# Branch B's value products, two heads at a time between the column halves of TensorE

### Which function is being tuned?

```python
def stick_breaking_attention(q, k, v, q_gain, k_gain):
    ...
        z = jnp.einsum('bqhd,bshd->bhqs', qb, k).astype(jnp.float32) * scale
        log_beta = jax.nn.log_sigmoid(z)
        log_keep = jnp.where(strict, jax.nn.log_sigmoid(-z), 0.0)
        later = lax.cumsum(log_keep, axis=3, reverse=True) - log_keep
        a = jnp.where(strict, jnp.exp(log_beta + later), 0.0).astype(v.dtype)
        return jnp.einsum('bhqs,bshd->bqhd', a, v)
```

### What was edited?

The value products of a head leave the end of turn it (head it-2). In the odd turns 3, 5, 7 and 9 the values of heads it-3 and it-2 are issued together, behind the scores of head it and ahead of the output product. Within the pair the four source tiles go in order, and for each tile first the even head and then the odd one, so that successive products write opposite halves of the partitions of bank 6.

```diff
+            def values_of_pair(h0):
+
+                pe.wait_ge(s["a_exp"], h0 + 2)
+                if h0 == 0:
+                    pe.wait_ge(s["proj_out"], NJ)
+                else:
+                    pe.wait_ge(s["yb_out"], h0 // 2)
+                for st in range(TT):
+                    for h in (h0, h0 + 1):
+                        r = HD * (h % 2)
+                        mm = pe.matmul(bank(6, T - P * st, P * st, r, r + HD), vb[:, st, HD * h:HD * (h + 1)],
+                                       beta[h % 3][:, B_OFF[st]:B_OFF[st] + T - P * st],
+                                       start=(st == 0), stop=(st == TT - 1), skip_group_check=True)
+                        if st == TT - 1:
+                            mm.then_inc(s["yb_done"], 1)
+
             for it in range(HB + 2):
...
+                if it >= 3 and it % 2 == 1:
+                    values_of_pair(it - 3)
                 if 1 <= it <= HB:
                     out_product(it - 1)
...
                 if it < HB:
                     gate_product(it)
-                if it >= 2:
-                    h = it - 2
-                    pe.wait_ge(s["a_exp"], h + 1)
-                    if h == 0:
-                        pe.wait_ge(s["proj_out"], NJ)
-                    if h % 2 == 0 and h >= 2:
-                        pe.wait_ge(s["yb_out"], h // 2)
-                    r = HD * (h % 2)
-                    for st in range(TT):
-                        mm = pe.matmul(bank(6, T - P * st, P * st, r, r + HD), vb[:, st, HD * h:HD * (h + 1)],
-                                       beta[h % 3][:, B_OFF[st]:B_OFF[st] + T - P * st],
-                                       start=(st == 0), stop=(st == TT - 1), skip_group_check=True)
-                    mm.then_inc(s["yb_done"], 1)
```

### What does the profiler show before the change?

One profiled execution on the slowest core, in us unless ns is written; L12 is line 12 of the kernel. 1 busy time (PEld: TensorE's weight loads), 2 busy tenths in 40 slices (PEclk: granted clock), 3 DMA queues, 4 the chain that ended last, 5 costly groups with the idle time before them and its releaser, 6 DMA issues.

```text
span 2039.7 us, 17878 instructions
## 1 busy us (share of the span) xinstructions
PE 1670.9 (82%) x5626; PEld 946.5 (46%) x5626; DVE 1443.5 (71%) x3353; ACT 579.5 (28%) x1272; POOL 632.1 (31%) x542
## 2 busy tenths in 40 slices
PE   4999989999998898999888867777877676667676
PEld 3533446667786565556555523334433222222222
DVE  5353642668328788887778899878777878887876
ACT  2111114664224253442211223222222222222221
POOL 0000001110003433334333545444444544445441
PEclk8999998999999999999899978878898988888888
DMA  9633020221449999999999999999999999999995
GB/s 375 250 131 118 7 88 10 77 93 57 163 177 372 385 419 419 401 398 406 406 420 420 419 417 405 421 419 419 420 420 421 420 419 420 420 419 419 420 419 228
DMA packets 89183, 659.79 MB, mean 323 GB/s; under 512 B 9968, under 2 KB 10240, under 8 KB 15488
## 3 DMA queue, kind: packets, MB, share of 16 engines
q0 software_dynamic: 73728, 536.90, 63.9%
q1 hardware_dynamic: 14768, 120.75, 15.0%
q10 hardware_dynamic: 592, 0.98, 0.1%
HBM read 655.52 MB, written 2.82 MB: 323 GB/s over the span
## 4 chain that ended last, share of the span: by engine, by line
PE 41%; DMA 34%; DVE 12%; issue 7%; ACT 4%; POOL 2%; SPq 0%; DVEq 0%; POOLq 0%; PEldq 0%; ACTq 0%
DMA sb<-uv_table,sb 33%; PE ps L1121 11%; PE ps L663 6%; PE ps L665 4%; PE ps L770 3%; PE ps L984 3%; DVE sb L2071 2%; DVE sb L2095 2%; POOL sb L2238 2%; PE ps L1023 2%; PE ps L1028 2%; PE ps L784 1%; PE ps L949 1%; DMA sb<-w_mod 1%; PE ps L1047 1%
## 5 line engine op out<-in xcount | busy, mean ns | idle before, releaser
L1121 PE MATMUL ps<-sb 128*128 128x512 f32 x1424 | 774.1, 689 | 273.0 <-ACT sb L1515 269.3
L2238 POOL DMA_INDIRECT sb<-uv_table,sb x512 | 605.1, 1182 | 870.9 <-PE ps L1121 657.4
L2071 DVE CUSTOM_DVE_ANT_0 sb<-sb 128x1024 f32<-128x1024 f32 x512 | 625.2, 1221 | 248.1 <-DMA sb<-uv_table,sb 240.1
L1121 PEld LDWEIGHTS ps<-sb 128*128 128x128 f32 x1424 | 292.3, 217 | 695.2 <-ACT sb L1515 392.0
L1515 ACT ACTIVATE sb<-sb 128x128 f32<-128x128 f32 x356 | 132.0, 397 | 607.1 <-DVE sb L2080 602.1
L2095 DVE SCALAR_TENSOR_TENSOR sb<-sb 128x512 f32<-128x512 f32 x304 | 214.7, 748 | 2.2
L1504 ACT ACTIVATE sb<-sb 128x2 f32<-128x2 f32 x256 | 51.7, 202 | 396.3 <-DVE sb L2071 396.2
L2200 POOL TENSOR_TENSOR sb<-sb 128x128 f32<-128x128 f32 x8 | 13.1, 1636 | 422.8 <-DVE sb L1776 422.8
L663 PE MATMUL ps<-sb 128*128 128x512 f32 (+1 forms) x304 | 125.2, 563 | 0.1
L984 PE MATMUL ps<-sb 128*128 128x256 f32 (+1 forms) x576 | 117.8, 359 | 0.3 <-issue 0.3
L984 PEld LDWEIGHTS ps<-sb 128*128 128x128 f32 x576 | 100.5, 197 | 30.8 <-issue 20.4
(11 more groups left out here) (281 smaller groups left out, 1776.7 us busy)
## 6 DMA issues: line engine op xcount, KB each, us to landing
sb<-w_mod SPq DMA_DIRECT2D x11, 2048.0 KB, 9.6
sb<-w_pq SPq DMA_DIRECT2D x18, 1152.0 KB
sb<-w_merge SPq DMA_DIRECT2D x24, 768.0 KB
sb<-w_proj SPq DMA_DIRECT2D x8, 2048.0 KB, 8.9
sb<-w_merge SPq DMA_DIRECT2D x6, 2304.0 KB, 9.0
sb<-w_out SPq DMA_DIRECT2D x8, 1024.0 KB, 10.5
sb<-uv_table,sb POOLq DMA_INDIRECT x512, 27.7
sb<-w_merge SPq DMA_DIRECT2D x3, 1536.0 KB, 6.5
```

What stands on the lines that cost most here:

```text
L1121: mm = pe.matmul(bank(2 * (t % 2) + f), dgw[m % NDG], row_v(n)[:, T * f:T * (f + 1)], start=(i == 0), stop=(i == PH * PK - 2))
L2071: dve.tensor_tensor_reduce(out=row_u(n), in0=row_u(n), in1=n2_tm(u // PH), scale=1.0, scalar=0.0, op0=ALU.mult, op1=ALU.add, accum_out=dot ...
L2238: pool.indirect_dma_start(out=ring[PLACE[n]], out_offset=None, in_=uv_table, in_offset=bass.IndirectOffsetOnAxis(ap=experts[u % 4][:, i:i ...
```

### How long did it take before?

| | before |
|---|---|
| median of 3 runs | 2040.77 us (2039.7 to 2041.16) |
| span of the profiled execution | 2039.7 us |
| lowest of the 3 runs, the time that agrees with that span | 2039.7 us |
| mean granted TensorE clock | 0.910 |
| TensorE (PE) busy, whole span | 1670.9 us, 82% |
| VectorE (DVE) busy | 1443.5 us, 71% |
| ScalarE (ACT) busy | 579.5 us, 28% |
| 342 to 460 us: PE, DVE, ACT busy | 114.82, 73.16, 76.66 of 118 us |
| 342 to 460 us: granted TensorE clock | 1.00 |

### Did it help?

New time over old: 1.0031, so close to no change.

The changed kernel takes 2047.8 us (median of 5), the kernel before 2041.16 us (median of 5). The ratio is 1.0031, 95% interval 1.0019 to 1.0043: slower by 0.3%. Measured again beside other kernels it took 2049.26 us against 2041.84 us, ratio 1.0038 (1.0024 to 1.0053).

What follows compares the result with a forecast made beforehand. After the third turn a closed ScalarE and VectorE loop of 14.14 us a turn was taken to set branch B's pace, with TensorE almost full. Terms: -1.7 + 0.3 = -1.4 us, giving 2039.3 us, range 2035.5 to 2045.5.

Steps and rivals of the forecast that it cites:

- the first product moved away lets the fourth turn begin up to 1.7 us earlier: Branch B's first turns: taking head 0's values (2.30 us) from ahead of head 3's scores starts turn four 1.7 us earlier.
- two heads alternating between column halves overlap: Pairs in branch B: both column halves run at the same time, so a pair takes some 2.4 us.
- The row it was inferred from: [rows 3]: alternating products, 64 matmuls of 128 columns over 64 rows in 2.03 us, 0.25 ns a column against 0.9.
- the odd turn then needs 2.4 + 9.35 + 2.36 = 14.1 us of TensorE: Branch B's odd turns: pair 2.4, output product through gate product 9.35, next scores 2.36; just fits the 14.14 us loop.
- the gain is passed on: After branch B: later stages were expected to pass on the net -1.4 us.
- the last pair costs at most 0.3 us more than one head: End of branch B: the last pair starts when the last exponential ends, adding at most 0.3 us.
- the strongest way to a slower kernel: Branch B: halves not overlapping with 128 rows, pair 4.6 us, +5 to 6 us, 2046.5 us; slower by over 0.2%: 0.19.

### Why was the prediction wrong?

The main cause of the measured outcome is TensorE's clock. The change makes each pair of value products wait for the exponential of its second head. TensorE stands idle for 2.6 to 3.4 us ahead of three of the four pairs, the granted clock falls from 1.00 to 0.50, and a pair that takes 2.38 us at full clock (so the first one did) takes 4.5 us. At 2.4 GHz for 1.00, 0.50 is the lower of the two levels, 1.2 GHz. The stage of branch B grew from 131.03 to 137.77 us. With nothing changed but extra matmuls put into that idle time, all four pairs took 2.38 us at 1.00 and the stage 131.28 us: filling the gaps gave back 6.49 us of the 6.74. The same holds up to the first gather from memory, some 280 us behind the start of the stage: it came 6.65 us later with the change and 0.17 us later with the gaps filled.

In whole time, a kernel with the output product moved ahead of the pair and the rest of the gap filled took 2041.3 us (ratio to before 0.9998, interval 0.9988 to 1.0007), and the changed kernel, beside the same runs of before, 2049.26 us (1.0038, 1.0024 to 1.0053). The Trainium skill, "TensorE: Matmul & The Clock Gate", Part 1 (the HAM clock gate), names the same two levels, half rate when idle and full rate when busy, and says that K, the granted share, took only these two values in three measured kernels; the trace agrees with 0.50 and 1.00 in whole stretches, and 0.77 or 0.83 stand where a stretch contains both: the fall inside the idle time, the return inside the product behind the pair.

Point by point:

- *That the first product moved away lets the fourth turn begin up to 1.7 us earlier.* Right. ScalarE began that turn at 375.03 us before and at 373.18 after, 1.85 us earlier, or 1.80 from the start of the stage (337.03 and 336.98).
- *That two heads alternating between column halves overlap, also over 128 rows, and a pair takes some 2.4 us.* Right as a mechanism: 2.38 us at full clock, against 3.94 with the same pair issued head after head, and 2.30 for a single head before. The row it was inferred from, 0.25 ns a column against 0.9, shows a factor of 3.6, which is more than the two halves gave here: 4.60 us against 2.38 is 1.9. The Trainium skill, "TensorEngine Tiling (Array Packing)", Theoretical Speedup, gives up to 2x for a dimension of 64 or less; 4.60 us, two single heads of 2.30, against 2.38 agrees with that.
- *That the pair may start only when the second exponential ends, and that the odd turn then needs 2.4 + 9.35 + 2.36 = 14.1 us of TensorE and just fits.* This is the step that failed: the 2.4 us for the pair, taken together with a wait ahead of it that was priced at nothing. The wait itself was foreseen rightly, and at full clock the turn did fit. But the durations in the sum had been measured at full clock, in turns in which TensorE was never idle for more than 0.71 us at a time. The even turns, which now have no value product, let TensorE arrive early: it finished the scores of turn 5 at 398.7 us and waited until 402.11. The first term became 4.53 us and the output product behind it 2.30 instead of 1.93. The trace before held the warning, 13 us behind the last head: a gate product behind 2.78 us of idle time took 5.41 us at a mean clock of 0.68, and the same 16 matmuls in the branch, without such a gap, 3.62 to 3.69.
- *That the gain is passed on.* Wrong too, even at full clock. With the gaps filled the stage took 0.25 us more than before, not 1.4 less. In turn 8 the output product of TensorE waits for a tanh of the gate product of turn 7, and this gate product now stands behind a whole pair: VectorE's last addition began 111.79 us behind the start of turn 0's gate product in the filled kernel (449.70, 337.91) and 112.39 us behind it before (449.42, 337.03). Of the 1.80 us won in turn 3 only 0.60 are left there, and the last pair takes more than that.
- *That the last pair costs at most 0.3 us more than one head.* Mis-sized. Even at full clock VectorE's next step, which waits for head 6, now starts only at the pair's end, since both heads end together (before it started at 453.14, inside the last head's product); ScalarE went on 3.73 us after the pair's start in the filled kernel (452.55 to 456.28) against 3.01 us before (452.26 to 455.27), +0.7. At half clock it was 5.89 us (455.96 to 461.85), +2.9.
- *That the strongest way to a slower kernel is halves that do not overlap, 2046.5 us.* The number was near, the mechanism was not what happened. Its sum is also low: three odd turns late by 1.7 to 2.2 us and 2.3 at the end, less the gain of 1.7, are 5.7 to 7.2 us and not 5 to 6. A kernel that has that mechanism was run (gaps filled, no alternation): four pairs of 3.9 us at clock 1.00, 2048.08 us. In time it can't be told from the change, 2047.8 us (1.0032, 1.0019 to 1.0044, against 1.0031, 1.0019 to 1.0043); in the trace it can, by the first pair and the clock.

What stays open is part of the whole time. With the gaps filled and nothing moved the kernel took 2044.9 us, 2.7 us more than before (ratio 1.0017, 1.0007 to 1.0027), though it reached the first gather only 0.17 us later. From the first gather to the end, single profiled executions of these kernels took 1424.4 to 1430.3 us, in no order that follows the pairs, and this kernel's was 3.7 us longer there than the one before. Why, no run shows. Executions of the kernel before differ among themselves by 7.5 us (2037.92 to 2045.39). With the output product ahead the kernel is 1.92 us longer in the stage and equal in the median; 1.1 us of that came back ahead of the first gather, where the product behind the 2.78 us of idle time ran at full clock in this execution.

### What carries over to other kernels?

When a change gathers work of TensorE behind a wait, add up the idle time that it opens ahead of that work as well, and do not price what follows such a gap with durations from a stretch that had none: behind gaps of 2.6 to 3.4 us the same pair took 4.5 us instead of 2.38. Look in the old trace for a product that already stands behind a gap and compare it with its like. A gap can be shortened with a product that depends on nothing new: moving the output product ahead of the pair took the time from 2047.8 back to 2042.26 us with no work added, though two of the four pairs still took 4.07 us. And look at the granted clock of the few microseconds in question: over 118 us the mean said 0.92, over the pair it said 0.50.

### What did the hardware show that was not expected?

- Equal gaps, unequal clocks: the first gate product of branch C stood behind the same 2.78 or 2.79 us of idle time in all eight profiled executions. In four of them (one of them the changed kernel's second) it took 3.72 us at a clock of 1.00; in the other four, the kernel before among them, 5.13 to 5.41 us at a mean clock of 0.68 to 0.71.
- The same within one execution: TensorE was idle for 1.92 us twice, 29 us apart. Behind the first gap the clock was 1.00 and the pair took 2.38 us, behind the second it was 0.59 over the first 1.96 us and the pair took 4.07 us. There the clock was still at 1.00 through the whole gap and fell when the pair was already running. The same last pair behind a gap of 2.88 us took 4.54 us in one execution of the changed kernel and 3.73 us, at a clock of 0.63, in another.
- Idle times of up to 0.78 us ahead of a pair never moved the clock: it was 1.00 over every pair behind one.
- Two float32 value products over 128 rows and 64 columns each ran side by side in the two column halves: 2.38 us for two heads against 2.30 us for one.
- Issued head after head, two heads on opposite halves took 3.94 us and not 4.60. Why is not shown.
